# Gathering V rows by token blocks and dealing a front's pieces by load, in a hybrid decoder trunk with PEER experts

**Profile.** One profiled execution on the slowest core, in us unless ns is written; L12 is line 12 of the kernel. 1 busy time (PEld: TensorE's weight loads), 2 busy tenths in 40 slices (PEclk: granted clock), 3 DMA queues, 4 the chain that ended last, 5 costly groups with the idle time before them and its releaser, 6 DMA issues.

```text
span 3275.7 us, 26155 instructions
## 1 busy us (share of the span) xinstructions
PE 2674.0 (82%) x7328; PEld 1257.3 (38%) x7328; DVE 2236.5 (68%) x4922; ACT 750.7 (23%) x1676; POOL 2178.2 (66%) x2074
## 2 busy tenths in 40 slices
PE   7876678998987858998888777899888787777778
PEld 3444333344444423343435433344435443222223
DVE  1549974569759995467858997457966997444443
ACT  2321121223221221223222112122322121111111
POOL 0024677777776677777776677777776666777775
PEclk9888889999999989999999989999999898999999
DMA  5248999999999999999999999999999999999998
GB/s 190 78 147 297 335 351 400 406 407 371 372 403 380 338 352 388 406 406 407 377 385 385 358 362 352 407 406 406 372 374 406 360 358 357 409 409 410 409 409 328
DMA packets 351442, 1185.41 MB, mean 362 GB/s; under 512 B 37666, under 2 KB 38212, under 8 KB 351044
## 3 DMA queue, kind: packets, MB, share of 16 engines
q0 software_dynamic: 294912, 1073.87, 85.1%
q1 hardware_dynamic: 56388, 109.88, 9.0%
HBM read 1181.52 MB, written 2.10 MB: 361 GB/s over the span
## 4 chain that ended last, share of the span: by engine, by line
DVE 25%; POOL 23%; DMA 18%; PE 16%; issue 16%; ACT 1%; DVEq 0%; POOLq 0%
POOL v_ring L479 11%; POOL u_ring L479 11%; DMA u_ring<-in_peer_u,experts 10%; PE peer_acc L1275 8%; DMA v_ring<-in_peer_v,experts 8%; DVE u_ring L1003 5%; PE act_bank L1062 4%; DVE work L763 2%; DVE work L752 2%; DVE xs L1013 2%; PE dve_banks L1062 1%; DVE work L760 1%; DVE work L749 1%; DVE work L942 1%; DVE work L944 1%
## 5 line engine op out<-in xcount | busy, mean ns | idle before, releaser
L1275 PE MATMUL peer_acc<-v_ring,diag 128*128 128x512 f32 x3712 | 1826.7, 631 | 540.1 <-DMA v_ring<-in_peer_v,experts 282.9
L479 POOL DMA_INDIRECT u_ring<-in_peer_u,experts x1024 | 1094.6, 1069 | 583.6 <-issue 300.6
L479 POOL DMA_INDIRECT v_ring<-in_peer_v,experts x1024 | 1078.1, 1053 | 497.9 <-issue 241.2
L1003 DVE SCALAR_TENSOR_TENSOR u_ring<-u_ring,h 128x1024 f32<-128x1024 f32 x768 | 941.3, 1226 | 558.0 <-DMA u_ring<-in_peer_u,experts 543.6
L1275 PEld LDWEIGHTS peer_acc<-v_ring,diag 128*128 128x128 f32 x3712 | 692.0, 198 | 1559.3 <-issue 860.9
L680 ACT ACTIVATE diag<-ident,wts 128x128 f32<-128x128 f32 x928 | 339.9, 396 | 1142.5 <-PE peer_acc L1275 928.0
L1003 DVE SCALAR_TENSOR_TENSOR u_ring<-u_ring,dve_banks 128x1024 f32<-128x1024 f32 x256 | 312.6, 1221 | 253.9 <-DMA u_ring<-in_peer_u,experts 251.3
L1062 PE MATMUL act_bank<-w_ring,hT 128*128 128x512 f32 x768 | 348.5, 601 | 0.7 <-ACT hT L519 0.7
L1062 PEld LDWEIGHTS act_bank<-w_ring,hT 128*128 128x128 f32 x768 | 148.9, 195 | 190.1 <-issue 188.8
L1149 PE MATMUL act_bank<-hT,w_ring 128*128 128x256 f32 x768 | 173.9, 381 | 0.0
L1149 PEld LDWEIGHTS act_bank<-hT,w_ring 128*128 128x128 f32 x768 | 147.2, 192 | 38.6 <-issue 20.7
(11 more groups left out here) (161 smaller groups left out, 1596.1 us busy)
## 6 DMA issues: line engine op xcount, KB each, us to landing
w_ring<-in_w_in SPq DMA_DIRECT2D x24, 2048.0 KB, 18.8
w_ring<-in_peer_w_q SPq DMA_DIRECT2D x16, 2048.0 KB, 18.3
w_ring<-in_w_out SPq DMA_DIRECT2D x8, 2048.0 KB, 18.9
u_ring<-in_peer_u,experts POOLq DMA_INDIRECT x1024, 9.9
v_ring<-in_peer_v,experts POOLq DMA_INDIRECT x1024, 9.8
xs<-in_x SPq DMA_DIRECT2D x4, 512.0 KB, 7.1
keysT<-in_peer_sub_keys SPq DMA_DIRECT2D x2, 1024.0 KB, 16.6
out<-xs SPq DMA_DIRECT2D x4, 512.0 KB, 6.8
```

The source lines that it names most:

```text
L479: pool.indirect_dma_start(ring[:, n % depth, :], None, table, bass.IndirectOffsetOnAxis(ap=experts[:, tile % TILES, e:e + 1], axis=0),).th ...
L1003: tell(nc.vector.scalar_tensor_tensor(out=row, in0=row, scalar=1.0, in1=h, op0=ALU.mult, op1=ALU.mult, accum_out=dots[:, c % 2, s:s + 1]), ...
L1275: ins = nc.tensor.matmul(peer_acc[:, j * 512:(j + 1) * 512], diag[:, (v_count(c, s) - 1) % DIAGS, :], v_ring[:, n % V_RING, j * 512:(j + 1 ...
```

**Old kernel.**

- time, median of 3 runs (lowest to highest): 3281.9 us (3280.04 to 3284.26)
- profiled execution: its time / its span: 3277.48 / 3275.7 us
- TensorE matmul busy: 2674.0 us, 82%
- VectorE busy: 2236.5 us, 68%
- ScalarE busy: 750.7 us, 23%
- GpSimd busy: 2178.2 us, 66%
- gathers (software queue): 1073.87 MB, 85.1% of 16 engines' span
- weights and the rest (hardware queue): 109.88 MB, 9.0%
- chain that ended last: DVE 25%, POOL 23%, DMA 18%, PE 16%, issue 16%

**Reference program.**

```python
def block(xb):                                   # 128 tokens
    q = (xb @ w_q).reshape(tb, PEER_HEADS, 2, PEER_D_KEY // 2)
    s = jnp.einsum('thcd,hckd->thck', q, sub_keys)
    top_s, top_i = lax.top_k(s, kk)              # kk = 16
    cand = top_s[:, :, 0, :, None] + top_s[:, :, 1, None, :]
    cand_idx = top_i[:, :, 0, :, None] * PEER_N_KEYS + top_i[:, :, 1, None, :]
    best_s, best_pos = lax.top_k(cand.reshape(tb, PEER_HEADS, kk * kk), kk)
    expert = jnp.take_along_axis(cand_idx.reshape(tb, PEER_HEADS, kk * kk), best_pos, axis=-1)
    gate = jax.nn.softmax(best_s, axis=-1)
    u = u_tab[expert]                            # rows of 1024 floats
    act = jax.nn.gelu(jnp.einsum('td,thkd->thk', xb, u), approximate=False)
    w = gate * act
    return jnp.einsum('thk,thkd->td', w, v_tab[expert])
```

**Change tried.** A V gather now fetches the 16 picks of 8 tokens instead of one pick of 128 tokens. Its row numbers, and later its weights, are laid out by VectorE (`spread`) and moved across partitions by a matmul with a constant (`block_of`); VectorE then copies the row numbers to `v_index`, and multiplies the weights by a constant (`place_of`) into one 128 x 32 matrix for each slot. A slot's sum is four matmuls of 256 columns, each with that same matrix, into the four 32-row groups of `peer_acc`. The diagonals of ScalarE and the V slots of VectorE are gone; a tile's sum is added to `xs` in 16 pieces of 32 x 256. ScalarE's PSUM banks go from 3 to 2. A front's pieces each have a load, and `interleave` deals out equal loads per slot, where it dealt out equal numbers.

```diff
-DIAGS = 4
-ACT_BANKS = 3
+ACT_BANKS = 2
-V_EVERY = 8
-LEAD = 10
+PICK_TOKENS = 8
+COL_TILE = 32
+LEAD_SLOTS = 16
+LEAD_LOAD = 2
...
+    SPREAD_AT, FLIP_AT, INDEX_AT = 6, 8, 10
...
+    PRODUCT_LOAD = 2
+    ROUTE_LOADS = (3, 4, 5, 4, 6)
...
+    def front_loads():
+
+        loads = [1] * NORM_PARTS
+        for p in range(MID_STEPS):
+            loads += [PRODUCT_LOAD] * PRODUCT_PARTS[p]
+            loads.append(0 if p < QK_AT + 2 else 1 if p < ATTN_AT else 2)
+        return loads + [ROUTE_LOADS[p % ROUTE_TILE] for p in range(ROUTE_PARTS)]
+
+    FRONT_LOAD = sum(front_loads())
+    PART_ENDS = list(itertools.accumulate(front_loads() * FRONTS))
...
             for s in range(SLOTS):
                 slot_u(0, s)
-            done = 0
+                index(0, s)
+            done = PARTS_ALONE
             for n in range(CHUNKS * SLOTS):
                 c, s = divmod(n, SLOTS)
                 if c + 1 < CHUNKS:
                     slot_u(c + 1, s)
-                if s == 0:
-                    begin(c)
-                due = min(n + 1, LEAD) + (n + 1) * PARTS // (HALF * PH * SLOTS)
-                for _ in range(due - done):
-                    next(parts, None)
-                done = due
+                begin(c, s)
+                if c + 1 < CHUNKS:
+                    index(c + 1, s)
+                due = (PART_ENDS[PARTS_ALONE - 1] + LEAD_LOAD * min(n + 1, LEAD_SLOTS)
+                       + (n + 1) * FRONT_LOAD // (HALF * PH * SLOTS))
+                while done < len(PART_ENDS) and PART_ENDS[done] <= due:
+                    next(parts)
+                    done += 1
                 slot_v(c, s)
...
# GpSimd
+                        if s == 0:
+                            pool.wait_ge(index_ready, c + 1)
                         if n >= V_RING:
-                            old_c, old_s = divmod(n - V_RING, SLOTS)
-                            pool.wait_ge(v_added if by_vector(old_c, old_s) else v_used, v_count(old_c, old_s))
-                        gather(v_rows, v_ring, V_RING, v_landed, c, s)
+                            pool.wait_ge(v_used, n - V_RING + 1)
+                        gather(v_rows, v_ring, V_RING, v_landed, n, v_index[:, c % 2, s:s + 1])
...
# ScalarE
-                nc.scalar.activation(diag[:, n % DIAGS, :], ident[:], ACT.Copy,
-                                     scale=wts[:, c % 2, s:s + 1]).then_inc(diag_ready, 1)
...
# VectorE
-                v = xs[:, tile % TILES, :]
-                tell(nc.vector.tensor_tensor(v, v, peer_acc[:], ALU.add), peer_added, "peer_added")
+                for a in range(COL_TILES):
+                    tokens = slice(a * COL_TILE, (a + 1) * COL_TILE)
+                    for j in range(COL_TILES):
+                        v = xs[tokens, tile % TILES, j * V_COLS:(j + 1) * V_COLS]
+                        ins = nc.vector.tensor_tensor(v, v, peer_acc[j * COL_TILE:(j + 1) * COL_TILE,
+                                                                     a * V_COLS:(a + 1) * V_COLS], ALU.add)
+                tell(ins, peer_added, "peer_added")
...
+            def index(c, s):
+
+                tile, head = divmod(c, PH)
+                if s == SPREAD_AT:
+                    rows = experts[:, tile % TILES, head * TOPK:(head + 1) * TOPK]
+                    tell(nc.vector.tensor_tensor(spread[:], over_tokens(rows), own_token, ALU.mult),
+                         spread_ready, "spread")
+                if s == INDEX_AT:
+                    dve.wait_ge(slot_filled, 2 * c + 1)
+                    if c >= 2:
+                        dve.wait_ge(v_used, (c - 1) * SLOTS)
+                    tell(nc.vector.tensor_copy(v_index[:, c % 2, :], index_bank), index_ready, "index")
+
+            def begin(c, s):
+                tile, head = divmod(c, PH)
+                if s == 0:
+                    if c % PH == 0 and c > 0:
+                        add_tile(tile - 1)
+                    dve.wait_ge(act_ready, c + 1)
+                    link(nc.vector.tensor_tensor(wts[:, c % 2, :], acts[:, c % 2, :],
+                                                 gates[:, tile % TILES, head, :], ALU.mult))
+                    tell(nc.vector.tensor_tensor(spread[:], over_tokens(wts[:, c % 2, :]), own_token, ALU.mult),
+                         spread_ready, "spread")
+                if s == 1:
+                    dve.wait_ge(slot_filled, 2 * c + 2)
+                    if c >= 2:
+                        dve.wait_ge(v_used, (c - 1) * SLOTS)
+                    full = [P, COL_TILES, PER_TILE, COL_TILE]
+                    tell(nc.vector.tensor_tensor(
+                        v_wts[:, c % 2].rearrange("p (a r) t -> p a r t", r=PER_TILE),
+                        wts_bank.rearrange("p (a r) -> p a r", r=PER_TILE).unsqueeze(3).to_broadcast(full),
+                        place_of[:].unsqueeze(1).to_broadcast(full), ALU.mult), wts_ready, "wts")
...
-                tell(nc.vector.scalar_tensor_tensor(out=v, in0=v_ring[:, n % V_RING, :],
-                                                    scalar=wts[:, c % 2, s:s + 1], in1=v,
-                                                    op0=ALU.mult, op1=ALU.add), v_added, "v_added")
...
# TensorE
+            def index(c, s):
+
+                if s == FLIP_AT:
+                    pe.wait_ge(spread_ready, 2 * c + 1)
+                    if c > 0:
+                        pe.wait_ge(wts_ready, c)
+                    nc.tensor.matmul(index_bank, spread[:].rearrange("p t k -> p (t k)"), block_of[:],
+                                     start=True, stop=True).then_inc(slot_filled, 1)
+
+            def begin(c, s):
+
+                if s == 0:
+                    pe.wait_ge(spread_ready, 2 * c + 2)
+                    pe.wait_ge(index_ready, c + 1)
+                    nc.tensor.matmul(wts_bank, spread[:].rearrange("p t k -> p (t k)"), block_of[:],
+                                     start=True, stop=True).then_inc(slot_filled, 1)
...
-                pe.wait_ge(diag_ready, v_count(c, s))
-                for j in range(D // 512):
-                    ins = nc.tensor.matmul(peer_acc[:, j * 512:(j + 1) * 512], diag[:, (v_count(c, s) - 1) % DIAGS, :],
-                                           v_ring[:, n % V_RING, j * 512:(j + 1) * 512],
-                                           start=(e == 0), stop=last)
+                for j in range(COL_TILES):
+                    ins = nc.tensor.matmul(
+                        peer_acc[j * COL_TILE:(j + 1) * COL_TILE, a * V_COLS:(a + 1) * V_COLS],
+                        v_wts[:, c % 2, s, :], v_ring[:, n % V_RING, j * V_COLS:(j + 1) * V_COLS],
+                        start=(head == 0 and r == 0 and a % 2 == 0),
+                        stop=(head == PH - 1 and r == PER_TILE - 1), skip_group_check=True)
                 ins.then_inc(v_used, 1)
```

More of the change, by code:

```diff
@@ L11 @@
+import itertools
 import math
@@ L78, in trunk @@
     HPC = GPC // 2
-    V_DVE = SLOTS // V_EVERY
-    V_PE = SLOTS - V_DVE
+    BLOCKS = P // PICK_TOKENS
+    PER_TILE = COL_TILE // PICK_TOKENS
+    COL_TILES = P // COL_TILE
+    V_COLS = D // COL_TILES
+    SPREAD_AT, FLIP_AT, INDEX_AT = 6, 8, 10
     HTOK = HALF * P
@@ L129, in trunk @@
     PRODUCT_PARTS = [2 * (product_at(p) is not None) for p in range(MID_STEPS)]
-    PARTS = NORM_PARTS + MID_STEPS + sum(PRODUCT_PARTS) + ROUTE_PARTS
-    PARTS_ALONE = PARTS - ROUTE_PARTS + ROUTE_TILE
+    PARTS_ALONE = NORM_PARTS + MID_STEPS + sum(PRODUCT_PARTS) + ROUTE_TILE
+    def front_loads():
[6 more added lines that the diff above has]
+    PART_ENDS = list(itertools.accumulate(front_loads() * FRONTS))
     tiles = range(HALF)
@@ L275, in trunk @@
         wts = sb("wts", [P, 2, SLOTS])
-        diag = sb("diag", [P, DIAGS, P])
+        block_of = sb("block_of", [P, BLOCKS])
+        token_of = sb("token_of", [P, PICK_TOKENS])
+        place_of = sb("place_of", [P, PER_TILE, COL_TILE])
+        spread = sb("spread", [P, PICK_TOKENS, TOPK])
+        v_index = sb("v_index", [P, 2, BLOCKS], U32)
+        v_wts = sb("v_wts", [P, 2, BLOCKS, COL_TILE])
         peer_acc = ctx.enter_context(nc.psum_tensor("peer_acc", [P, D], F32))
@@ L283, in trunk @@
         h_last = dve_banks[:, 0:D]
+        slot_bank = ctx.enter_context(nc.psum_tensor("slot_bank", [P, 512], F32))
+        index_bank, wts_bank = slot_bank[:, 0:BLOCKS], slot_bank[:, BLOCKS:2 * BLOCKS]
         x_loaded = [sem(f"x_loaded{t}") for t in range(TILES)]
@@ L323, in trunk, with interleave @@
         act_ready = sem("act_ready")
+        spread_ready = sem("spread_ready")
+        slot_filled = sem("slot_filled")
+        index_ready = sem("index_ready")
         wts_ready = sem("wts_ready")
-        diag_ready = sem("diag_ready")
         v_used = sem("v_used")
-        v_added = sem("v_added")
         peer_added = sem("peer_added")
         block = ctx.enter_context(nc.Block())
[L332 to L349, removed]
+        def interleave(front, slot_u, slot_v, begin, index):
```

(69 more changed lines are left out.)

**Effect.** The edit hardly moved the run time (-0.47%).

The kernel after takes 3265.06 us (median of 5 runs, 3262.99 to 3268.05); the kernel before took 3281.3 us in the same comparison. The ratio is 0.9953 (95% interval 0.9939 to 0.9967): 16 us faster, where 77 us were forecast. The profiled execution has a span of 3261.4 us, against 3275.7.

A forecast was written before the change was run, and what follows sets the result against it. Outside the opening, the prediction took the kernel as mostly bound by its DMA engines, with VectorE slowing gathers in routing stretches. It summed 3282 - 90 + 16 = 3208, rounded to 3205 us, range 3120 to 3275.

The forecast's parts named there:

- the dealing by load: Routing parts take 52% of a front's slots instead of 29%; expected to return 60% of 150 us, 90 us.
- the stretches where VectorE has the routing: Stretches where gathers fall behind 410 GB/s, VectorE busy 192 of 215 and 250 of 300 us; 150 us counted lost.
- the first stretch: Routing stretch of 215 us at 296 GB/s, VectorE busy 192 us; counted as losing 60 us against 410 GB/s.
- the second stretch: Routing stretch of 300 us at 362 GB/s, VectorE busy 250 us; counted as losing 35 us, two more fronts like it.
- the last tile's 16 adds: In the tail, after the last tile's V sums: 16 adds at 0.35 us, put at 4 us.
- all adds: On VectorE: 128 partial adds at about 0.35 us, 45 us of the 127 us of new work.
- V slots that go: VectorE's 96 V slots, 123 us removed, against 127 us of new work, so its total hardly changes.
- the routing loss: Time lost to slower gathers while VectorE has the routing: 150 us, of which 60%, 90 us, expected back.
- routings that come too late: Some later heads' routings come about two slots after the gather queue wants them, costing some 4 us a front.
- The new layout without its adds: TensorE's V sums become shorter if the four column groups overlap; they limit few stretches, so nothing was counted.
- The rival of the forecast: Column matmuls run serially; VectorE loses 1.5 us per TensorE wait, twice per 64 chunks: near 3390 us; slower 0.16.

**Why the prediction was wrong.**

The direction was right; the size was not, and the measured 3265 us lies inside the range of 3120 to 3275 us but far from its likeliest value of 3205. The main cause: the new layout of the V sums has to be put back to tokens and columns by 16 adds a tile, which hold up the gathers at the tile ends. With one add in their place the kernel took 3224 us, so they cost 41 of the 57 us that the rest of the change gains; the forecast had 4 us for them. The second: the dealing by load was to give 90 us, and gave 61 to 63 us with the new layout and only 23 us without it.

- **What could be won was sized rightly in total, in part by luck.** The forecast counted 150 us as lost in the stretches where VectorE has the routing, from GB/s and VectorE's busy time. (Its own terms, 60 + 35 + 2 x 35, give 165.) With VectorE's U sums cut to an eighth the kernel before took 3131 us, 150 us less. But that run relieves VectorE everywhere, and up to the 129th gather, at 453 us, it was only 31 us ahead of the kernel before, where the forecast had 60 us for the first stretch. Some 15 of these 60 us were a misreading: the stretch was read from 205 us on, and the first gather starts at 225.6 us. From 225 us on 315 GB/s passed, a loss of 195 x (1 - 315/410) = 45 us:

```profile
225.00:420.00 195.00, 119.05 (x365) 68.43 (x364) 176.29 (x535) 28.32 (x66) 121.32 (x108) 0.82 0.87 315
```

The DMA share of 0.96 in the second stretch did not show the loss; the bytes moved did (362 GB/s, and 403 once VectorE was relieved).

- **The adds were a mis-sized term.** The forecast put 4 us on the last tile's 16 adds, and set the 45 us of all adds against the 123 us of V slots that go, as if VectorE's time were one sum. The V slots that went were spread over the chunks; the adds stand in a row between a tile's last V sum and the next chunk's weights. One tile's adds took 6.88 us, where one add of 128 x 1024 took 1.22 us: 8 x (6.88 - 1.22) = 45 us, of which 41 us were measured under the new dealing and 43 us under the old. The timeline of the kernel after has the chain at a tile end: adds, then the weights, TensorE idle for 7.61 us, V ring full, GpSimd's next gather 8.49 us late, and the DMA share of that stretch of 30 us at 0.75 (0.90 with one add, 1.03 before). Each add of 32 x 256 took 417 ns, where the forecast had 350, near the 346 ns of an operation of 64 x 128. An operation of the kernel before with the same 256 columns, but on all 128 partitions, took 424 ns, and an add of 128 x 1024 took 1220 ns. A quarter of the partitions saves next to nothing; the columns count.

```profile
L837 DVE TENSOR_TENSOR work<-dve_banks,causal 128x256 f32<-128x256 f32 x16 | 6.8, 424 | 2.4 <-PE dve_banks L1194 1.9
```

The Trainium skill, VectorE: DVE Perf Modes, "Why `tensor_reduce` can't reduce along partition axis", says that VectorE streams along the free dimension in 128 separate lanes; these three durations agree.

- **The dealing was worth 23 us alone and 61 to 63 us with the new layout, not 90.** The kernel before with the dealing by load alone took 3258 us. It raised the routing stretch from 1000 to 1300 us from 362 to 392 GB/s, but squeezed the projections into fewer slots: from 560 to 640 us TensorE had 91 products with weights for 56, GpSimd waited 25.9 us for its V sums instead of 8.7, and 350 GB/s passed where 407 had. At the 129th gather it was 30 us ahead of the kernel before, at the 385th 1 us behind, and so again in the next two fronts (a front is the other work of a layer for one pair of tiles); only the last front's gain stayed. With the new layout the same dealing took the kernel from 3328 to 3265 us, and with one add from 3285 to 3224 us. The forecast took 60% of the routing loss and charged nothing for where the other pieces went. It did charge some 12 us for routings that come too late; GpSimd's waits for routings behind the first came to 17.7 us, for 23.9 before, so this was not seen.

- **The new layout without its adds counted for nothing in the forecast, and is worth 33 us once the dealing needs it.** Of the dealing alone (3258 us) and dealing with the layout and one add (3224 us), the second is 33 us faster; with pieces dealt by number the layout and one add took 3285 us, 5 us slower than before. (With one add for 16 the second layer picks other experts, so other rows are fetched there.) That the 33 us come from TensorE's shorter V sums is argued, from the wait in the projections; the diagonals of ScalarE and the V slots of VectorE went in the same edit, and no run parts them. The four column groups do overlap: a slot's eight matmul records span 0.64 us at the full granted clock, where the four records of a slot before took 1.73 us for as many columns in all. The Trainium skill, TensorEngine Tiling (Array Packing), "Key Properties", says that different tiles can load weights and multiply in parallel; the trace agrees.

- **The rival of the forecast fell.** It had four matmuls one after another and VectorE losing 1.5 us at each wait for TensorE, near 3390 us. In the trace VectorE waits 0.9 us in all for the matmul that moves the weights. TensorE does wait for VectorE at the start of chunks, 228 us in all for the spread weights and 126 us for the laid-out ones, where before it waited 256 us for ScalarE's diagonals. With the front pieces there dealt one slot later these waits were 232 and 133 us and the kernel took 3265.2 us, so these pieces are not their reason; what the waits cost was not found.

With the layout first the runs give 3281 + 5 (layout with one add, dealt by number) - 61 (dealing by load) + 41 (adds) = 3266; the forecast had 0, -90 and 4 for these three, and 12 for late routings. With the dealing first it is 3281 - 23 (dealing alone) - 33 (layout with one add) + 41 (adds). Both are differences between the same runs, so they come out at the measured 3265 by themselves; they give sizes and are no further proof. The opening is 7.4 us longer by the trace, and with the dealing alone less than 1 us, so it comes with the layout. That TensorE there waits on two banks of ScalarE instead of three is a guess that was not tried: from 50 to 100 us it is busy 45.9 us, and was 50.0 us before.

**What to carry to other kernels.**

Price an operation by where it stands, not by its engine's total: 45 us of adds in eight blocks on the path from one tile to the next cost 41 us, although VectorE's busy total hardly moved (2236.5 us before, 2252.2 after). When a schedule is evened out for one engine, look at which engine the other pieces then crowd: two changes that were worth -23 us and +47 us alone came to -16 us together, because the layout lets the dealing keep what it gains. And a layout that makes a matmul cheap is paid for where its result is unpacked.

**What the runs showed of the hardware.**

With V sums alone on TensorE the granted clock fell to 0.51 from 2800 to 3000 us, which is its 1.2 GHz level, and over the whole span it went from 0.94 to 0.71. TensorE was busy 84.6 of those 200 us, where the wider V sums before had kept it busy 153.6 us at 0.99. A slot's sum then took 1.08 us instead of 0.64 us. With one add per tile 410 GB/s passed in this stretch at the same clock of 0.51, as many as before, so there it cost nothing. Elsewhere it may have: the products of 512 columns with weights took 652 ns in the mean for 601 before, most of them 592 ns and some twice as long; what this cost the kernel no run shows. DMA shares of 1.03 were read at 407 to 410 GB/s, and 0.96 at 362 GB/s, so a share of 0.96 isn't 4% from the ceiling.
